# Gate-and-up of each expert moved ahead of the turn and down product of the expert before it

## What was changed

On PE the order becomes: gate-up(e), rows(e+1), turn(e-1), turn of rows(e+1), down(e-1). The first expert has no turn and down behind it, and the last expert's turn and down come after the loop. The gate-up of odd experts writes bank 6 in place of bank 1. ACT and DVE follow the same order. The bodies of the loads, of the stores and of each product stay as they are. The diff:

```diff
--- before.py
+++ after.py
@@ -290,6 +290,7 @@
         num_ps, inter_ps, upd_ps = heads(6, 0), heads(7, 1), heads(3, 2)
 
 
+        GUB = (1, 6)
         BRB = ((4, 5, 6), (0, 1, 7))
         mrg = [mix[:, 512 * b:512 * b + 512] for b in range(3)]
         fin = mix[:, 4096:4096 + KC * LAT]
@@ -971,7 +972,7 @@
 
                 for k in range(KC):
                     for half in range(2):
-                        last = mm(bank[1][64 * half:64 * half + 64, :], xgT[s][:, k, :], cut(wA, 4096 * half, KC, FE)[:, k, :],
+                        last = mm(bank[GUB[s]][64 * half:64 * half + 64, :], xgT[s][:, k, :], cut(wA, 4096 * half, KC, FE)[:, k, :],
                                   start=k == 0, stop=k == KC - 1)
                 last.then_inc(done_.sem, 1)
 
@@ -996,28 +997,39 @@
                 pe.wait_ge(*since(mo_xk[l], 1))
                 moe_x(mo_xT[l])
 
-                def pair(j, last):
-
+                def expert(j, s, last=False, first=False):
+
+                    e = 2 * j + s
+                    pe.wait_ge(gu_full[s], 32 * j + (32 + l * 16 * E))
+                    wait_alone(pe, *since(mo_xc[l], e + 1))
+                    moe_gate_up(s, (slotA, slotB)[s], mo_gu[l])
+                    if not last:
+                        wait_alone(pe, *since(mo_oh[l], e + 2))
+                        moe_rows(l, 1 - s, mo_xs[l])
+                    if not first:
+                        wait_alone(pe, *since(mo_a[l], e))
+                        moe_turn(1 - s, mo_aT[l])
+                    if not last:
+                        wait_alone(pe, *since(mo_xk[l], e + 2))
+                        moe_x(mo_xT[l])
+                    if not first:
+                        down(j if s else j - 1, 1 - s)
+
+                def down(j, s):
+
+                    pe.wait_ge(dn_full[s], 16 * j + (16 + l * 8 * E))
+                    wait_alone(pe, *since(mo_ac[l], 2 * j + (s + 1)))
+                    moe_down(s, (slotA, slotB)[s], mo_d[l])
+                expert(0, 0, first=True)
+                expert(0, 1)
+                with pe.Fori(1, E // 2 - 1) as j:
                     for s in range(2):
-                        e = 2 * j + s
-                        w = (slotA, slotB)[s]
-                        pe.wait_ge(gu_full[s], 32 * j + (32 + l * 16 * E))
-                        wait_alone(pe, *since(mo_xc[l], e + 1))
-                        moe_gate_up(s, w, mo_gu[l])
-                        if not (last and s == 1):
-                            wait_alone(pe, *since(mo_oh[l], e + 2))
-                            moe_rows(l, 1 - s, mo_xs[l])
-                        wait_alone(pe, *since(mo_a[l], e + 1))
-                        moe_turn(s, mo_aT[l])
-                        if not (last and s == 1):
-                            wait_alone(pe, *since(mo_xk[l], e + 2))
-                            moe_x(mo_xT[l])
-                        pe.wait_ge(dn_full[s], 16 * j + (16 + l * 8 * E))
-                        wait_alone(pe, *since(mo_ac[l], e + 1))
-                        moe_down(s, w, mo_d[l])
-                with pe.Fori(0, E // 2 - 1) as j:
-                    pair(j, False)
-                pair(E // 2 - 1, True)
+                        expert(j, s)
+                expert(E // 2 - 1, 0)
+                expert(E // 2 - 1, 1, last=True)
+                wait_alone(pe, *since(mo_a[l], E))
+                moe_turn(1, mo_aT[l])
+                down(E // 2 - 1, 1)
                 pe.wait_ge(*since(ro_done[l], 1))
                 n = pe.value_load(ownI[0:1, XBLK[l]:XBLK[l] + 1], min_val=0, max_val=XBLK[l])
                 pe.wait_ge(*since(mo_y[l], E - 1))
@@ -1348,7 +1360,7 @@
                 fn(xgT[s].rearrange("p (h c) n -> p c h n", h=2), cut(bank[0], 0, KC // 2, 2, BLK), ACT.Copy).then_inc(done_.sem, 1)
 
             def moe_silu(s, done_):
-                fn(gs[s][64:128, :], bank[1][0:64, :], ACT.Silu).then_inc(done_.sem, 1)
+                fn(gs[s][64:128, :], bank[GUB[s]][0:64, :], ACT.Silu).then_inc(done_.sem, 1)
 
             def moe_turned(s, done_):
                 fn(aT[s], cut(bank[2], 0, FE // P, BLK), ACT.Copy).then_inc(done_.sem, 1)
@@ -1432,22 +1444,29 @@
                 moe_x(0, mo_xc[l])
                 act.wait_ge(*since(ro_done[l], 1))
 
-                def pair(j, last):
+                def expert(j, s, last=False, first=False):
+
+                    e = 2 * j + s
+                    act.wait_ge(*since(mo_gu[l], e + 1))
+                    moe_silu(s, mo_s[l])
+                    if not last:
+                        act.wait_ge(*since(mo_xs[l], e + 2))
+                        moe_rows(mo_xk[l])
+                    if not first:
+                        act.wait_ge(*since(mo_aT[l], e))
+                        moe_turned(1 - s, mo_ac[l])
+                    if not last:
+                        act.wait_ge(*since(mo_xT[l], e + 2))
+                        moe_x(1 - s, mo_xc[l])
+                expert(0, 0, first=True)
+                expert(0, 1)
+                with act.Fori(1, E // 2 - 1) as j:
                     for s in range(2):
-                        e = 2 * j + s
-                        act.wait_ge(*since(mo_gu[l], e + 1))
-                        moe_silu(s, mo_s[l])
-                        if not (last and s == 1):
-                            act.wait_ge(*since(mo_xs[l], e + 2))
-                            moe_rows(mo_xk[l])
-                        act.wait_ge(*since(mo_aT[l], e + 1))
-                        moe_turned(s, mo_ac[l])
-                        if not (last and s == 1):
-                            act.wait_ge(*since(mo_xT[l], e + 2))
-                            moe_x(1 - s, mo_xc[l])
-                with act.Fori(0, E // 2 - 1) as j:
-                    pair(j, False)
-                pair(E // 2 - 1, True)
+                        expert(j, s)
+                expert(E // 2 - 1, 0)
+                expert(E // 2 - 1, 1, last=True)
+                act.wait_ge(*since(mo_aT[l], E))
+                moe_turned(1, mo_ac[l])
                 act.wait_ge(*since(ro_done[l], 1))
                 n = act.value_load(ownI[0:1, XBLK[l]:XBLK[l] + 1], min_val=0, max_val=XBLK[l])
                 with act.If(n > 0):
@@ -1876,7 +1895,7 @@
                                 bc(ro["places"][l][:, :, bass.ds(b, 1)], P, n, BLK), ALU.is_equal).then_inc(done_.sem, 1)
 
             def moe_act(s, o):
-                return V.tensor_tensor(act_[s][64:128, :], gs[s][64:128, :], bank[1][64:128, :], ALU.mult).then_inc(o.sem, 1)
+                return V.tensor_tensor(act_[s][64:128, :], gs[s][64:128, :], bank[GUB[s]][64:128, :], ALU.mult).then_inc(o.sem, 1)
 
             def factors1(l):
 
@@ -1991,19 +2010,29 @@
                     moe_onehot(l, s, s, mo_oh[l])
                 route_rest(l)
 
-                def pair(j, last):
+                def expert(j, s, last=False, first=False):
+
+                    e = 2 * j + s
+                    dve.wait_ge(*since(mo_s[l], e + 1))
+                    moe_act(s, mo_a[l])
+                    if not last:
+                        moe_onehot(l, s, e + 2, mo_oh[l])
+                    if not first:
+                        result(j if s else j - 1, 1 - s)
+
+                def result(j, s):
+
+                    dve.wait_ge(*since(mo_d[l], 2 * j + (s + 1)))
+                    dve.wait_ge(*since(mo_st[l][s], 32 * j + 16))
+                    V.tensor_copy(yS[s], bank[3 + s]).then_inc(mo_y[l].sem, 1)
+                expert(0, 0, first=True)
+                expert(0, 1)
+                with dve.Fori(1, E // 2 - 1) as j:
                     for s in range(2):
-                        e = 2 * j + s
-                        dve.wait_ge(*since(mo_s[l], e + 1))
-                        moe_act(s, mo_a[l])
-                        if not last:
-                            moe_onehot(l, s, e + 2, mo_oh[l])
-                        dve.wait_ge(*since(mo_d[l], e + 1))
-                        dve.wait_ge(*since(mo_st[l][s], 32 * j + 16))
-                        V.tensor_copy(yS[s], bank[3 + s]).then_inc(mo_y[l].sem, 1)
-                with dve.Fori(0, E // 2 - 1) as j:
-                    pair(j, False)
-                pair(E // 2 - 1, True)
+                        expert(j, s)
+                for s in range(2):
+                    expert(E // 2 - 1, s, last=True)
+                result(E // 2 - 1, 1)
                 dve.wait_ge(*since(mo_st[l][0], 16 + 16 * E))
                 nx = dve.value_load(ownI[0:1, XBLK[l]:XBLK[l] + 1], min_val=0, max_val=XBLK[l])
                 with dve.If(nx > 0):
```

## The program it belongs to

```python
def run_block(args):
    xblk, e = args
    return (jax.nn.silu(xblk @ w_gate[e]) * (xblk @ w_up[e])) @ w_down[e]
...
yb = lax.map(run_block, (xb, block_e)).reshape(slots, d)
return jax.ops.segment_sum(yb * buf_w[:, None], buf_tok, num_segments=n + 1)[:n]
```

## Where the time went without the edit

| what | value |
|---|---|
| median of three runs | 2265.91 us |
| profiled execution, its own time | 2263.04 us |
| its span | 2261.3 us |
| PE busy | 2004.9 us (89%) |
| DVE, ACT busy | 718.7 us (32%), 468.3 us (21%) |
| DMA, mean over the span | 250 GB/s |
| expert loop of layer 0 | from about 750 to 1235 us |
| expert loop of layer 1 | from about 1744 to 2226 us |
| mean granted TensorE clock | 0.956 of full speed |

### One profiled run, no edit

One profiled execution on the slowest core, in us unless ns is written; L12 is line 12 of the kernel. 1 busy time (PEld: TensorE's weight loads), 2 busy tenths in 40 slices (PEclk: granted clock), 3 DMA queues, 4 the chain that ended last, 5 costly groups with the idle time before them and its releaser, 6 DMA issues. The chain is left out here.

```text
span 2261.3 us, 23114 instructions
## 1 busy us (share of the span) xinstructions
PE 2004.9 (89%) x8626; PEld 1032.3 (46%) x8626; DVE 718.7 (32%) x1652; ACT 468.3 (21%) x899; POOL 44.0 (2%) x64
## 2 busy tenths in 40 slices
PE   6999989889997899999998599989787988888884
PEld 2556444565443333333333358777674333333332
DVE  2894223365324211111111595324633111111112
ACT  4111133322003111111111401332202211111111
POOL 1010000000000000000000210000000000000000
PEclk8999999999998999999999799999897999999997
DMA  9772111100352599999996564321071999999993
GB/s 388 267 279 93 56 56 56 38 19 29 144 189 109 237 429 428 429 428 428 429 428 252 179 256 168 112 93 38 29 302 79 402 428 429 428 429 428 429 428 143
DMA packets 64896, 565.97 MB, mean 250 GB/s; under 512 B 7616, under 2 KB 7616, under 8 KB 30912
## 3 DMA queue, kind: packets, MB, share of 16 engines
q1 hardware_dynamic: 51216, 510.87, 55.3%
q0 software_dynamic: 13616, 54.27, 6.5%
HBM read 543.35 MB, written 21.76 MB: 250 GB/s over the span
## 5 line engine op out<-in xcount | busy, mean ns | idle before, releaser
L657 PE MATMUL psum<-hT,ring 128*128 128x512 f32 (+1 forms) x1664 | 586.4, 511 | 17.0 <-ACT hT L1179 9.0
L657 PEld LDWEIGHTS psum<-hT,ring 128*128 128x128 f32 x1664 | 317.9, 194 | 257.1 <-issue 230.2
L657 PE MATMUL psum<-slotA,mix 128*64 128x512 f32 x1536 | 345.5, 599 | 22.1 <-DMA slotA<-w_up_dram 20.6
L657 PE MATMUL psum<-slotB,mix 128*64 128x512 f32 x1536 | 344.5, 597 | 19.4 <-DMA slotB<-w_up_dram 18.4
L1179 ACT ACTIVATE mix<-psum 128x512 f32<-128x512 f32 (+2 forms) x290 | 149.5, 538 | 971.4 <-PE psum L657 933.7
L657 PEld LDWEIGHTS psum<-slotA,mix 128*64 128x64 f32 x1536 | 113.1, 138 | 227.7 <-issue 227.7
L657 PEld LDWEIGHTS psum<-slotB,mix 128*64 128x64 f32 x1536 | 113.2, 137 | 224.7 <-issue 224.7
L1879 DVE TENSOR_TENSOR mix<-mix,psum 64x512 f32<-64x512 f32 x64 | 44.3, 691 | 489.1 <-ACT mix L1179 489.1
L1901 DVE CUSTOM_DVE_ANT_0 slotB<-slotB,slotA 128x1024 f32<-128x1024 f32 x160 | 183.7, 1218 | 26.0 <-ACT slotA L1179 25.9
L657 PE MATMUL psum<-hT,mix 128*64 128x512 f32 x768 | 180.1, 602 | 9.3 <-DVE mix L1875 9.3
L2003 DVE COPY mix<-psum 128x512 f32<-128x512 f32 x64 | 44.3, 692 | 379.3 <-PE psum L657 379.3
(11 more groups left out here) (195 smaller groups left out, 1013.3 us busy)
## 6 DMA issues: line engine op xcount, KB each, us to landing
slotA<-w_gate_dram SPq DMA_DIRECT2D x32, 2048.0 KB, 9.9
slotA<-w_up_dram SPq DMA_DIRECT2D x32, 2048.0 KB, 14.4
slotA<-w_down_dram SPq DMA_DIRECT2D x32, 2048.0 KB, 11.4
slotB<-w_gate_dram SPq DMA_DIRECT2D x32, 2048.0 KB, 10.1
slotB<-w_up_dram SPq DMA_DIRECT2D x32, 2048.0 KB, 14.5
slotB<-w_down_dram SPq DMA_DIRECT2D x32, 2048.0 KB, 11.4
ring<-win_dram SPq DMA_DIRECT2D x52, 1024.0 KB, 4.9
slotB<-wmod_t_dram POOLq DMA_DIRECT2D x40, 1024.0 KB, 7.1
```

Source lines behind the costliest of these rows:

```text
L657: return nc.tensor.matmul(o, a, b, start=start, stop=stop)
```

## Expected

Both expert loops were taken as near two limits, DMA and PE. Turn losses of 39 and 15 us, 4 us at layer 1's start and about 3 us per layer end sum to about 64 us: 2328 us, range 2300 to 2352.

## Measured

Run time went up by 7.7%.

The kernel after takes 2437.53 us (median of four runs, 2433.68 to 2442.85) against 2264.99 us before (median of four); the ratio is 1.0766, 95% interval 1.0745 to 1.0787. It is slower by 172 us, nearly three times what was forecast. The span of the profiled execution grows by 174.2 us, from 2261.3 to 2435.5 us.

The account below looks back on a forecast made before the run.

Parts of the forecast that it names:

- closed loop: Load queue: gate-up(e+1), down(e), down weights, store, gate and up of e+3, gate-up(e+3); two experts take 33.4 us (layer 0), 31.7 (layer 1).
- the stretch on TensorE: From a gate-up's start to the issue behind the down product: 15.69 us in layer 0, 13.97 us in layer 1.
- the stretch of the loads: Down weights, store, next gate and up: 15.3 us of transfer plus about 2.3 us for an idle queue to start and land.
- the 0.1 us that its sum added: Unexplained last term in layer 0's turn: 15.7 + 15.3 + 2.3 + 0.1 = 33.4 us for two experts.
- 15 us in its turns: Layer 1's loss over 14 turns of two experts, each 31.7 us where it was 30.6.
- 4 us at its start: Layer 1 loses some 4 us at its start, where it ran ahead of the loads before.
- the forecast 31.7: Time in us for two experts in layer 1 under the new loop; before 30.6.
- the forecast 33.4: Time in us for two experts in layer 0 under the new loop; before 30.6, 39 us lost over 14 turns.
- the change hardly removes a wait on TensorE: Claim of hardly any gain on PE: row gathers already stand between gate-up and turn; no size given.
- The ends of the layers: At each layer's end down(30) comes behind gate-up(31), costing about 3 us each.
- The strongest way to the other side: Loads restart without idling engines, earlier gate-up closes layer 1's gaps: 15.3 us an expert, about 2265 us; within 0.2% given 4%.

## Review

### Why the prediction was wrong

**The main cause.** The loads of the expert weights run in one queue with a fixed order: gate and up of e, down of e, store of e-2. The change puts the down product of e behind the gate-up of e+1, and with it everything that the queue keeps behind that product, gate and up of e+3 included. The queue runs dry (DMA share 0.86 and 0.91 in the two layers, where it was 1.01), and TensorE waits 139 us in all for the up weights of odd experts. With gate and up issued ahead of the down weights, and everything else of the change kept, the kernel took 2260.82 us, a ratio of 0.9986 (interval 0.9969 to 1.0002) to the kernel before. With the old order on the engines, and only the down load held back until the next down product had ended, it took 2390.49 us, 5.5% above the kernel before. The chain that the prediction gave, with its closed loop, is the right one; its price was not.

**Where the size went wrong.** It forecast 2328 us, in a range of 2300 to 2352; the time is 2437.53 us. (Its terms add up to 64 us, which on its 2265.91 us gives 2330; the slip of 2 us does not matter here.) Two terms of its turn were mis-sized: the stretch on TensorE, which had the lower clock at nothing, and the stretch of the loads.

- *The stretch on TensorE, from a gate-up to the issue of the next down load, was taken at the clock of the kernel before: 15.69 us in layer 0 and 13.97 us in layer 1.* It measured 18.57 us (1095.04 to 1113.61) and 15.67 us (2135.07 to 2150.74). The prediction's loop implies waits on TensorE, but it did not ask what they do to the clock. The granted clock fell to 0.50, its lower level (1.2 GHz), behind the wait of 3.77 us in the turn read, and behind the waits of 3.7 to 5.8 us the gate-up of the odd experts took 9.75 us on average in layer 0 and 9.16 us in layer 1 instead of 7.09. This lies inside the loop: slower matmuls end the down product later, and the next loads leave later. By these means it is 14 x 2.66 + 14 x 2.07 = 66 us over the 14 turns of each layer. With matmuls whose result nobody reads put into the waits, 8 a turn in layer 0 and 12 in layer 1, the kernel took 2402.31 us; with 6 and 10 it took 2398.36 us, 39 us less than without. So 39 us were seen to come back, and 66 us is an estimate for the case that nothing else moves. With the 6 and 10 matmuls the loop of layer 0 got 31 us shorter and that of layer 1 only 4 us, as the loads took longer there. The Trainium skill (TensorE: Matmul & The Clock Gate, section HAM oscillation — how this bites in real kernels) tells of this pattern, a wait for DMA behind which every tile starts throttled; the trace agrees, with 0.50 granted from 1096 to 1099 us right behind a wait of 3.77 us.
- *The stretch of the loads was 15.3 us of transfer and 2.3 us for an idle queue to start and land.* With the 0.1 us that its sum added, that is 17.7 us. It measured 18.8 us in one turn of layer 0 (1113.61 to 1132.4) and 19.4 us in one of layer 1 (2150.74 to 2170.18). Over all turns it is 19.0 us in both layers (37.36 - 15.69 - 2.66 and 35.06 - 13.97 - 2.07), 1.3 us more than forecast, about 37 us over 28 turns. There are two such loops, one for even and one for odd experts, on the same load engines. The down weights of the other slot were issued at 1128.90 us, 3.5 us ahead of the landing. The bytes bear out that they take a share of the engines there: from 1113.61 to 1132.40 us the engines moved 378 GB/s, which is 7.10 MB, and the loop's own transfers are 6.55 MB. The other 0.55 MB take 1.3 us at 428 GB/s. A run without them was not made.

Together the two terms explain both layers. Layer 1 was forecast to lose 15 us in its turns and 4 us at its start. It lost 66.6 us, as 14 turns from 1890.36 to 2381.19 us took 35.06 us each, 3.4 us more than the forecast 31.7. That is the sum of the two terms (2.07 and 1.3 us), not a third cause. In layer 0 the turns took 37.36 us in place of the forecast 33.4, and it lost 96.3 us in place of 39 us.

**What held.** The kernel got slower, as forecast, by the chain down product, down weights, store, gate and up, gate-up. That the change hardly removes a wait on TensorE held: with gate and up issued ahead of the down weights there is no measurable gain. The ends of the layers were forecast at 3 us each; they measured 6.1 and 5.3 us, with 2.8 and 1.5 us of slow clock in the last gate-up of each (9.87 and 8.61 us where it was 7.04 and 7.09). At full clock, with gate and up issued ahead, the end of the kernel grew by 3.1 us (52.0 against 49.0 us). The forecast turn of 33.4 us in layer 0 is near the 34.2 us that the kernel before took with its down load held back, in the turns of the second half of layer 0, where the granted clock was 1.00.

**The strongest way to the other side** that the prediction named, loads that restart so fast that nothing is lost, did not come: the load engines stood still from 1111 to 1114 us and moved 240 GB/s in the 3 us behind that, where the kernel before had 428 GB/s in layer 0 and 429 GB/s in layer 1.

### What to carry to other kernels

When work on one engine is reordered, write down for every wait of the load queue what now stands ahead of it, and also what the queue keeps behind that wait: a load whose own buffer is free may be held back by the one ahead of it. If a loop closes that way, its length is one stretch of compute and one stretch of loads, and the order of the queue has to follow the order of the work (here, gate and up ahead of down). Where a forecast brings new waits on TensorE, price the matmuls behind them at the lower clock too, as far as they lie on the loop.

### What was not expected of the hardware

The clock fell behind waits of 3.7 to 5.8 us in the middle of a loop that keeps TensorE 90% busy in layer 0, while in the kernel before waits of 1.5 us once per expert left it at 1.00. In between it went either way in these runs: behind a wait of 2.04 us one gate-up took 8.78 us, behind one of 2.55 us another took 7.09 us. Two waits of 3.28 us in one layer of one run (the kernel before with its down load held back) were followed by a gate-up of 10.04 us and by one of 7.09 us. Matmuls whose result nobody reads made a kernel 39 us faster, and they did it although TensorE was the engine that looked busiest.

The start of the idle load queue, in windows of the kernel after:

```profile
1109.50:1115.00 5.50, 5.50 (x30) 1.91 (x30) 0.69 (x1) 0.60 (x1) 0.00 (x0) 1.00 0.30 66
...
1114.00:1117.00 3.00, 3.00 (x16) 1.01 (x14) 0.28 (x1) 0.00 (x0) 0.00 (x0) 1.00 0.86 240
1117.00:1120.00 3.00, 3.00 (x16) 1.01 (x14) 0.00 (x0) 0.00 (x0) 0.00 (x0) 1.00 1.01 399
```

The load was issued at 1113.61 us; from 1114 to 1117 us 240 GB/s flowed, and 399 GB/s in the 3 us behind it, not yet the 428 GB/s of the kernel before. The DMA share is 0.86 from 1114 to 1117 us, so the engines were busy for most of that time and moved little. The time for an idle queue is thus, by these rows, partly a slow start and not only a delay. The store issued at 1114.65 us lies in the same window, and its part in this was not separated.
